# Compressed products last in each group, and other places for the transposes and the next tile's scores

### Which function is being tuned?

```python
def chunk(args):
    ...
    s_c = jnp.einsum('bqgrd,bngd->bqgrn', qc, kc) * scale          # compressed: 32-row means
    p_c = masked_softmax(s_c, m_c)
    o_c = jnp.einsum('bqgrn,bngd->bqgrd', p_c.astype(vc.dtype), vc)
    imp = p_c.sum(axis=3)
    ...
    top_v, top_i = lax.top_k(imp, k_sel)                           # chosen 64-row blocks
    ...
    o_s = jnp.einsum('bqgrk,bqgkd->bqgrd', p_s.astype(vg.dtype), vg)
    ...
    o_w = jnp.einsum('bqgrk,bkgd->bqgrd', p_w.astype(wr.dtype), wr[:, :, 1])
    return gc[..., 0:1] * o_c + gc[..., 1:2] * o_s + gc[..., 2:3] * o_w
```

### Which lines change?

The compressed products are made last in each group, after the last unit's products; the first of the unit's products now opens the bank. A semaphore of their own tells ScalarE and VectorE that a group is done, and the evacuation of a group's bank follows one item after. The places of "qt", "cmp", "pct" and "sel" between the units come from a new table, and the sample units stand after unit 15 of the last tile where they stood after unit 7.

```diff
--- before.py
+++ after.py
@@ -865,6 +865,21 @@
     return (4, P * (i + 1)) if i < 2 else (2, 4 * P) if i < 4 else (1, 8 * P)
 
 
+def places(i):
+
+    if i == 0:
+        return [(1, ("qt", 1, 0)), (2, ("qt", 1, 1)), (3, ("pct", 0)), (4, ("cmp", 1))]
+    if i == 1:
+        return [(1, ("qt", 2, 0)), (2, ("qt", 2, 1)), (3, ("pct", 1)), (4, ("cmp", 2))]
+    if i < 4:
+        return [(3, ("pct", i)), (4, ("qt", i + 1, 0)), (5, ("qt", i + 1, 1)), (6, ("cmp", i + 1))]
+    here = [(2, ("sel", i)), (5, ("pct", i))]
+    if i < 7:
+        return here + [(5, ("qt", i + 1, 0)), (6, ("qt", i + 1, 1)), (12, ("cmp", i + 1))]
+    here += [(4, ("qt", S_TILE, 0)), (8, ("cmp", S_TILE)), (15, ("pct", S_TILE))]
+    return here + [(15, ("su", s, br)) for s in range(NS) for br in range(2)]
+
+
 def schedule():
 
 
@@ -872,21 +887,9 @@
     for i in range(8):
         n_heads = heads_at_once(i)[0]
         units = [("u", i, h, br) for g in range(NKV) for br in (1, 0) for h in range(4 * g, 4 * g + 4, n_heads)]
-        if i < 7:
-            at = {8: (3, 4, 5, 9), 16: (1, 2, 4, 9), 32: (5, 6, 10, 20)}[len(units)]
-            after = [("qt", i + 1, 0), ("qt", i + 1, 1), ("cmp", i + 1), ("pct", i + 1)]
-        else:
-            at = (0, 1, 6) + (7,) * 2 * NS
-            after = [("qt", S_TILE, 0), ("cmp", S_TILE), ("pct", S_TILE)]
-            after += [("su", s, br) for s in range(NS) for br in range(2)]
         between = {}
-        for n, it in zip(at, after):
+        for n, it in places(i):
             between.setdefault(n, []).append(it)
-        if i < 3:
-            between.setdefault(2 if i < 2 else 1, []).insert(0, ("pct", i))
-            between = {n: [it for it in its if it != ("pct", i + 1) or i == 2] for n, its in between.items()}
-        if i >= 4:
-            between.setdefault(1, []).append(("sel", i))
         n_pairs = 2 if i >= 4 else 1
         for n in range(0, len(units), n_pairs):
             pair = units[n:n + n_pairs]
@@ -938,6 +941,7 @@
             calls += 1
         self.first_unit = {self.group_key(it): it for it in reversed(self.units)}
         self.last_unit = {self.group_key(it): it for it in self.units}
+        self.ends()
         self.last_s = {}
         for n, it in enumerate(self.items):
             if it[0] in ("u", "cmp"):
@@ -979,14 +983,19 @@
 
         return self.index[("su", NS - 1, 1)] + 6
 
+    def ends(self):
+
+        self.products_end, self.finish = {}, {}
+        for key in self.groups:
+            if key[0] == "p":
+                n = max(self.index[self.last_unit[key]] + 3, self.index[("pct", key[1])] + 1)
+                self.products_end.setdefault(n, []).append(key)
+                self.finish.setdefault(n + 1, []).append(key)
+        self.finish.setdefault(self.index[("su", NS - 1, 1)] + 4, []).append(("s",))
+
     def slot(self, it):
 
         return self.unit[it] % PT_SLOTS
-
-    def group_at(self, n):
-
-        it = self.unit_at(n)
-        return self.group[self.group_key(it)] if it and self.last_unit[self.group_key(it)] == it else None
 
 
 def taken(st, eng, n):
@@ -1106,14 +1115,16 @@
                 ins = pe.transpose(bank[0:w, k * P:(k + 1) * P], st.p[:, un % 3, a:a + w], st.ident[:, :])
             ins.then_inc(st.pt_ready, 1)
 
-    def compressed(key, out):
+    def compressed(key):
 
         i, g = key[1:]
+        out = out_of_group(st, plan.group[key], key)
         taken(st, pe, plan.index[("pct", i)])
         for h in range(4):
             for part in range(2):
-                pe.matmul(out[:, h * P:(h + 1) * P], st.vc_p[:, g, h, :], st.pct[:, i, g, part, :],
-                          start=(h == 0 and part == 0), stop=False)
+                ins = pe.matmul(out[:, h * P:(h + 1) * P], st.vc_p[:, g, h, :], st.pct[:, i, g, part, :],
+                                start=False, stop=(h == 3 and part == 1))
+        ins.then_inc(st.comp_done, 1)
 
     def samples():
 
@@ -1142,10 +1153,9 @@
         key = plan.group_key(it)
         group = plan.group[key]
         out = out_of_group(st, group, key)
-        if plan.group_key(plan.first_unit[key]) == key and plan.first_unit[key] in both:
+        first = plan.first_unit[key] in both
+        if first:
             bank_free(st, pe, plan, group)
-            if key[0] == "p":
-                compressed(key, out)
         for x in both:
             for pc in range(plan.first[x], plan.upto[x]):
                 pe.wait_ge(st.pt_taken[pc % 2], pc // 2 + 1)
@@ -1153,7 +1163,6 @@
             i, br = it[1], it[3]
             h = min(x[2] for x in both)
             g, nb = h // 4, plan.blocks(it)
-            last = plan.last_unit[key] in both
             slots = [plan.slot(x) for x in sorted(both, key=lambda x: x[2])]
             nh = len(both) * plan.n_heads(it)
             for b in range(nb):
@@ -1164,8 +1173,8 @@
                         pt = st.pt[part][:, slots[0], 0:nh * nb * P].rearrange("p (j k) -> p j k", j=nh)[
                             :, :, b * P:(b + 1) * P]
                     ins = pe.matmul(out[:, (h % 4) * P:(h % 4 + nh) * P].rearrange("p (j t) -> p j t", j=nh),
-                                    st.vhl[:, br, plan.first_block(it) + b, g, :], pt, start=False,
-                                    stop=(last and b == nb - 1 and part == 1))
+                                    st.vhl[:, br, plan.first_block(it) + b, g, :], pt,
+                                    start=(first and b == 0 and part == 0), stop=False)
         else:
             s, br = it[1:]
             pt = st.ptf[:, plan.slot(it), :]
@@ -1189,6 +1198,8 @@
             transposes(plan.unit_at(n - 2))
         if plan.unit_at(n - 3):
             products(plan.unit_at(n - 3))
+        for key in plan.products_end.get(n, []):
+            compressed(key)
         if n == plan.samples_at():
             samples()
 
@@ -1288,16 +1299,16 @@
                     ins = act.activation(st.p[:, un % 3, a:a + w], s[:, a:a + w], ACT.Exp,
                                          bias=st.nmax[:, un % 4, j:j + 1], accum_out=st.sums[:, un % 4, j:j + 1])
                 ins.then_inc(free, 1)
-        group = plan.group_at(n - 4)
-        if group is not None:
-            key = plan.groups[group]
-            act.wait_ge(st.pv_done, plan.call[plan.last_unit[key]] + 1)
+        for key in plan.finish.get(n, []):
+            group = plan.group[key]
             if key[0] == "p":
                 p_group = key[1] * NKV + key[2]
+                act.wait_ge(st.comp_done, p_group + 1)
                 if p_group >= 2:
                     act.wait_ge(st.o_sum, p_group - 1)
                 copy(st.osum[HD:P, group % 2, :], st.aux[0:HD, group % 2, :]).then_inc(st.o_half, 1)
             else:
+                act.wait_ge(st.pv_done, plan.call[plan.last_unit[key]] + 1)
                 copy(st.osm[:, :], st.aux[:, group % 2, :]).then_inc(st.o_small, 1)
         if n == plan.samples_at():
             act.wait_ge(st.samples_done, 1)
@@ -1569,9 +1580,10 @@
                                   negate=True).then_inc(st.max_ready, 1)
         if plan.unit_at(n - 2):
             pt_low(dve, st, plan, plan.unit_at(n - 2))
-        group = plan.group_at(n - 4)
-        if group is not None and plan.groups[group][0] == "p":
-            _, i, g = plan.groups[group]
+        for key in plan.finish.get(n, []):
+            if key[0] != "p":
+                continue
+            group, i, g = plan.group[key], key[1], key[2]
             dve.wait_ge(st.o_half, i * NKV + g + 1)
             low = st.aux[HD:P, group % 2, :].rearrange("p (c e t) -> p e c t", e=2, t=P)
             high = st.osum[HD:P, group % 2, :].rearrange("p (c e t) -> p e c t", e=2, t=P)
@@ -1840,6 +1852,7 @@
         st.prep_kn, st.prep_t, st.prep = sem("prep_kn"), sem("prep_t"), sem("prep")
         st.s_ready, st.pt_ready, st.pv_done = sem("s_ready"), sem("pt_ready"), sem("pv_done")
         st.o_sum, st.o_half, st.o_small = sem("o_sum"), sem("o_half"), sem("o_small")
+        st.comp_done = sem("comp_done")
         st.v_hi, st.v_lo, st.pct_hi = sem("v_hi"), sem("v_lo"), sem("pct_hi")
         st.max_ready, st.su_masked = sem("max_ready"), sem("su_masked")
         st.pc_step, st.pc_exp, st.pc_ready = sem("pc_step"), sem("pc_exp"), sem("pc_ready")
```

### Where does the old version spend its time?

The page is one execution under the profiler, slowest core; times in us unless marked ns, Lnnn a source line. Parts: engine busy times, 40 slices in busy tenths (PEclk is TensorE's granted clock), DMA queues, the critical chain, the costliest instruction groups (busy, mean ns, idle before and its releaser), DMA issues.

```text
span 3217.0 us, 47164 instructions
## 1 busy us (share of the span) xinstructions
PE 3019.4 (94%) x19259; PEld 2863.1 (89%) x19259; DVE 1361.2 (42%) x1996; ACT 881.7 (27%) x1636; POOL 474.3 (15%) x428
## 2 busy tenths in 40 slices
PE   7999999999999999979788888889899999999999
PEld 6999989999999998979676677776798999999999
DVE  6233242332323341557456677762725233333232
ACT  3001131111111121332345555551613111111111
POOL 3122310000000040000243333331231000000000
PEclk9999999999999999989779899996999999999999
DMA  3111111111111113310100000003031111111112
GB/s 115 47 46 39 46 33 46 45 43 43 46 39 46 40 40 106 124 42 30 52 1 1 1 1 1 1 23 86 14 108 34 45 46 46 39 46 39 46 45 75
DMA packets 52573, 142.01 MB, mean 44 GB/s; under 512 B 8602, under 2 KB 23834, under 8 KB 50970
## 3 DMA queue, kind: packets, MB, share of 16 engines
q1 hardware_dynamic: 52442, 140.22, 13.8%
HBM read 125.53 MB, written 18.73 MB: 45 GB/s over the span
## 4 chain that ended last, share of the span: by engine, by line
PE 81%; DVE 9%; ACT 5%; issue 2%; POOL 2%; DMA 1%; ACTq 0%; SPq 0%; DVEq 0%; POOLq 0%
PE acc L114 60%; PE acc L541 7%; PE acc L1106 3%; PE aux L1166 3%; DVE nmax L1567 2%; ACT p L1288 2%; DVE pt_l L1231 1%; PE aux L1179 1%; PE acc L1071 1%; ACT pt_h L1238 1%; PE acc L1072 1%; POOL p L1356 1%; DVE hlo L175 1%; POOL sqacc L212 1%; DVE hidlo L441 1%
## 5 line engine op out<-in xcount | busy, mean ns | idle before, releaser
L114 PE MATMUL acc<-hhi,whi 128*128 128x364 f32 x2496 | 555.4, 331 | 37.9 <-DVE hlo L175 19.6
L114 PE MATMUL acc<-hlo,whi 128*128 128x364 f32 x2496 | 554.5, 330 | 0.0
L114 PE MATMUL acc<-hhi,wlo 128*128 128x364 f32 x2496 | 554.1, 331 | 0.0
L114 PEld LDWEIGHTS acc<-hhi,whi 128*128 128x128 f32 x2496 | 436.0, 189 | 43.1 <-issue 18.6
L96 ACT ACTIVATE whi<-raw 128x1024 fp32r<-128x1024 f32 x168 | 177.2, 1055 | 1006.4 <-PE acc L114 996.8
L114 PEld LDWEIGHTS acc<-hhi,wlo 128*128 128x128 f32 x2496 | 436.9, 189 | 0.0
L114 PEld LDWEIGHTS acc<-hlo,whi 128*128 128x128 f32 x2496 | 436.0, 190 | 0.0
L449 DVE TENSOR_TENSOR x<-acc,x 128x1092 f32<-128x1092 f32 x128 | 165.9, 1296 | 477.3 <-PE acc L114 477.3
L114 PE MATMUL acc<-hidhi,whi 128*128 128x364 f32 x1536 | 343.6, 332 | 6.5 <-DVE hidlo L441 6.5
L114 PE MATMUL acc<-hidlo,whi 128*128 128x364 f32 x1536 | 340.1, 330 | 0.0
L114 PE MATMUL acc<-hidhi,wlo 128*128 128x364 f32 x1536 | 338.9, 328 | 0.0
(11 more groups left out here) (205 smaller groups left out, 4124.1 us busy)
## 6 DMA issues: line engine op xcount, KB each, us to landing
raw<-in_w_units_dram SPq DMA_DIRECT2D x168, 512.0 KB, 3.6
rraw<-in_w_rows_dram SPq DMA_DIRECT2D x10, 1024.0 KB, 4.9
x<-in_xT_dram SPq DMA_DIRECT2D x8, 546.0 KB, 7.8
x_spill<-x SPq DMA_DIRECT2D x1, 4368.0 KB, 16.8
x<-x_spill SPq DMA_DIRECT2D x8, 546.0 KB, 4.7
out_yT_dram<-x SPq DMA_DIRECT2D x8, 546.0 KB
cc<-in_cmp_pool_dram SPq DMA_DIRECT2D x16, 256.0 KB, 2.8
out_s_win_dram<-in_cache_win_dram SPq DMA_DIRECT2D x1, 3968.0 KB
```

The costliest lines, as they stand in the source:

```text
L114: ins = pe.matmul(st.acc[:, 3 * m_set + n, 0:PIECE], w[:, slot, c:c + P], h[:, k, n * PIECE:(n + 1) * PIECE], start=(k == 0 and n_pass == ...
```

### How fast was the old version?

| | before |
|---|---|
| median of three runs | 3222.24 us (3216.3 to 3225.84) |
| the profiled execution | 3219.07 us, span 3217.0 us |
| mean granted TensorE clock | 0.962 |
| TensorE matmul busy | 3019.4 us (94%) |
| VectorE busy | 1361.2 us (42%) |
| ScalarE busy | 881.7 us (27%) |
| GpSimd busy | 474.3 us (15%) |
| chain that ended last | PE 81%, DVE 9%, ACT 5%, issue 2%, POOL 2% |

### Faster or slower?

The edit hardly moved the run time (-0.32%).

The changed kernel took 3210.86 us, the median of ten runs (3206.9 to 3219.23), against 3222.49 us of ten runs of the kernel before: 11.6 us less, a ratio of 0.9968 with a 95% interval of 0.9958 to 0.9977. The profiled execution took 3211.04 us (span 3209.0) against 3219.07 before.

A forecast was written before the change was run, and what follows sets the result against it. TensorE was taken to bound the attention loosely, with many short waits on the other engines' softmax work. Waits of 14.8 + 3.9 = 18.7 us go, less 1.6 tail and 2 other waits: 15 us, 3222 to 3207 us, range 3193 to 3222.

The forecast's parts named there:

- The waits that go: In the attention, TensorE's waits for GpSimd's compressed probabilities (14.8 us) and for the split of their transposes (3.9 us) go.
- That all of that time is won: In the attention, the 18.7 us of removed waits count in full, all of the net 15 us on the path.
- That the order costs only a tail of about 1.6 us: At the last group's end, eight compressed products formerly done earlier put about 1.6 us on the tail.
- 2 us for other waits: In the attention, 2 us taken off for short waits on other engines that show once the long ones are gone.
- The clock: In the first tiles, a better clock may add some microseconds.
- The way to the other side: Samples eight units later lengthen their 40 us low-clock stretch by half; new waits; 3233 us; slower by over 0.3%: 0.10.

### Why the prediction held in its sum and not in its steps

The main cause of the measured 11.6 us is the new places of the items in the first four tiles. With the compressed products last and everything else in its old place the kernel took 3235.6 us; with the new places in tiles 0 to 3 added (and the transposes of tile 4's compressed probabilities) it took 3216.2 us on the same chip, 19.5 us less. In the trace of the change these tiles took 262.4 us against 283.9 before, and 17.6 us of the difference is TensorE's idle time. Against it stand losses in tiles 4 to 7, which took 503.0 us against 490.8. The new places from tile 4 on aren't that loss: with them the ratio to the kernel before is 0.9968, with the old ones there 0.9982.

**The waits that go.** It was forecast that 18.7 us of waits, 14.8 for GpSimd's compressed probabilities and 3.9 for their split, would vanish. Both did: no such wait is in the trace after. The distance behind it was misread: in the first tile it grew from three units to four, with two query items put in between, and not to seven; the second tile has seven, and had five. And while TensorE stood at 1580 us not all of the others were nearly idle: GpSimd, for which it waited, was busy for 7.01 of 10 us.

**That all of that time is won.** The 18.7 us were counted in full as time saved, by the greater distance. This step failed. With the order changed and only the transposes of the compressed probabilities moved, their wait fell from 15.1 to 2.3 us and the time by only 3.9 us (3235.6 to 3231.7); 10.8 us of other waits had come in. In the traces that kernel's tiles 0 to 3 were 8.3 us shorter and its tiles 4 to 7 were 6.5 us longer. With the queries and next scores of tiles 0 and 1 put back into the changed kernel it took 3220.5 us, a ratio of 0.9988 to the kernel before where the change has 0.9968, so some 6 us go with these places. A reading that fits is that a wait pays when other work is put into it, as the next tile's queries are in tiles 0 and 1 of the change. It isn't shown by itself, as both of these kernels also set the transposes of the compressed probabilities beside the queries. How the rest divides between queries and scores of tiles 2 and 3 wasn't measured.

**That the order costs only a tail of about 1.6 us.** This step failed too. The tail is right in kind and measured 0.86 us for the eight products. But the order alone made the kernel slower by 0.40%, some 13 us, which the prediction didn't have. In its trace VectorE waits 11 us longer for scores in tiles 4 to 7 (52.7 us against 41.6), and these tiles took 507.5 us against 490.8. That loss was measured with the old places. With the change's places, compressed products put first again in groups 1 to 3 of tiles 4 to 7 gave 3211.6 us, and behind the first pair 3210.6 us, no different from the change's 3210.9. What the order still costs in the change through the other twenty groups stays open.

**2 us for other waits.** This term was mis-sized. In tiles 4, 5 and 6 the change sets two small items side by side, the transposes of the compressed probabilities and the next tile's first queries. TensorE then waits 2.87, 2.88 and 2.85 us before a pair's products, 8.6 us in all, because VectorE splits the queries (1.23 us, behind a 1.03 us copy on ScalarE) before it splits the pair's last transposed piece. Before the change the longest wait of these products in tiles 4 to 7 was 1.7 us, and with the order alone none of them in tiles 4 to 6 was over 0.83 us. In sum the products' waits there grew from 5.3 to 11.7 us, 6.4 of the 9.0 us by which TensorE's idle time grew. No run parted the two items in the change, so what they cost in time is read from the trace and not measured, and kernels without them had tiles 4 to 7 no shorter (507.5 us with the order alone).

**The clock.** "Some microseconds" were allowed for it. In tiles 0 to 3 the mean granted clock rose from 0.81 to 0.84, and in tile 0 from 0.62 to 0.71, when the ten us from 1580 us, in which TensorE had stood for the compressed probabilities, were filled (3.57 us busy of ten at a granted clock of 0.50 became 7.58 at 0.85). The Trainium skill, "TensorE: Matmul & The Clock Gate", Part 1, says that "the default state is throttled, and activity releases the throttle"; this spot of the trace agrees with it.

**The way to the other side.** It was that the samples' later place would lengthen their stretch at the low clock, bring new waits and end at 3233 us. From the granted clocks of windows of 10 us that stretch is estimated at 58 us before and 65 us after, so it did grow, but it cost no time that the old places would save: with the last tile's old places the kernel took 3216.2 us, 0.9977, not less than the change.

So 15 us were forecast and 11.6 measured. An underrated gain in the first tiles (21.5 us in the trace) met losses in the later ones that were hardly counted, and that the two together came out near the forecast is luck, since neither was in the sum at its size. Of the 12.1 us lost in tiles 4 to 7 a part stands at the three waits; the rest isn't settled by these runs. Nor is each of these figures good to the microsecond: the stretch behind the attention, with nothing changed in it, took 3.5 us more in the trace after.

### What carries over to other kernels?

When a producer's result comes late, first look for independent work to put between producer and consumer; moving the consumer alone can turn one wait into others (a wait of 15.1 us fell to 2.3, and the time by 3.9 us). Don't set two small items side by side in a list that all engines walk in order: each brings copies on the other engines that go ahead of the units' own, and TensorE stood for 2.9 us each time. And time the reordering of a sum apart from the moved items: here the one alone cost some 13 us, and the items moved in the first four tiles won 19.5 us.

### What did the runs show of the hardware?

At the samples, from 2200 to 2240 us, TensorE is busy for all 40 of 40 us at a granted clock of 0.50 before the change, the lower of its two levels (1.2 of 2.4 GHz), and at 0.51 after. The matmuls there are small, 64 moving columns and 32 stationary ones for the values. In the kernel with the compressed products first again this goes on through eight windows of 10 us from 2190 to 2270 us, such as

```profile
2210.00:2220.00 10.00, 10.00 (x81) 6.09 (x73) 2.13 (x8) 1.55 (x6) 1.12 (x2) 0.50 0.36 107
...
2260.00:2270.00 10.00, 10.00 (x52) 6.95 (x50) 2.70 (x5) 1.60 (x5) 0.87 (x1) 0.50 0.00 0
```

while in the kernel before the granted clock was 0.98 from 2250 to 2260 us and 1.00 behind. A busy TensorE in the profile is thus not always one at full clock. The Trainium skill, "TensorE: Matmul & The Clock Gate", in its table of the two states in Part 1, puts the lower clock with an idle engine and the full one with a busy one; where the profile's busy time says 10 of 10 and the clock 0.50, the measurement decides, and busy time as the profile counts it is no sign of the higher clock.
